# Items of at most 64 tokens with unsplit fp32 weights in column strips of TensorE

**Profiler page.** The page is one execution under the profiler, slowest core; times in us unless marked ns, Lnnn a source line. Parts: engine busy times, 40 slices in busy tenths (PEclk is TensorE's granted clock), DMA queues, the critical chain, the costliest instruction groups (busy, mean ns, idle before and its releaser), DMA issues.

```text
span 2203.0 us, 33791 instructions
## 1 busy us (share of the span) xinstructions
PE 2117.9 (96%) x10634; PEld 1764.7 (80%) x10635; DVE 1572.3 (71%) x1687; ACT 1336.2 (61%) x1532; POOL 365.3 (17%) x317
## 2 busy tenths in 40 slices
PE   7999999897899999999999999999999999999995
PEld 5889867897678888888888888888888888888884
DVE  4321189676677679799769999986776898677756
ACT  5111179444556567587657878775655777565745
POOL 1000000033411112122202121221111212111201
PEclk9999989998899999999999999999999999999998
DMA  5121300434798679799959999998777999767955
GB/s 204 58 77 58 115 1 1 172 116 130 174 370 307 215 237 374 258 360 380 350 197 362 373 378 372 379 364 269 241 233 234 338 378 366 244 226 247 329 179 191
DMA packets 267046, 543.01 MB, mean 246 GB/s; under 512 B 14725, under 2 KB 31391, under 8 KB 266896
## 3 DMA queue, kind: packets, MB, share of 16 engines
q1 hardware_dynamic: 248896, 490.48, 62.6%
q0 software_dynamic: 18096, 51.82, 9.7%
HBM read 501.78 MB, written 42.78 MB: 247 GB/s over the span
## 4 chain that ended last, share of the span: by engine, by line
PE 92%; DVE 3%; issue 2%; DMA 2%; ACT 1%; POOL 0%; SPq 0%; ACTq 0%; POOLq 0%; DVEq 0%
PE ps L765 87%; PE ps L1005 2%; PE ps L1012 2%; PE ps L897 1%; DMA weight_ring<-in_final_norm_g 1%; DMA weight_ring<-in_w_mix_in 0%; DVE m_max L1499 0%; DVE work L1538 0%; ACT weight_ring L1324 0%; PE ps L952 0%; DVE work L1551 0%; DVE hT_lo L1453 0%; DMA work<-normed_rows,idx_far 0%; DVE weight_ring L1804 0%; DMA expert_lists<-pay,dest_i 0%
## 5 line engine op out<-in xcount | busy, mean ns | idle before, releaser
L765 PE MATMUL ps<-hT_hi,hT_lo 128*128 128x512 f32 (+1 forms) x4256 | 1387.0, 390 | 3.5 <-DVE hT_lo L1749 2.5
L765 PEld LDWEIGHTS ps<-hT_hi,hT_lo 128*128 128x128 f32 x4256 | 798.0, 189 | 171.1 <-issue 9.4
L1253 ACT ACTIVATE hT_hi<-weight_ring 128x2048 fp32r<-128x2048 f32 x417 | 785.6, 1912 | 180.9 <-PE ps L765 122.0
L1728 DVE TENSOR_TENSOR slots_between<-weight_ring,hT_hi 128x2048 fp32r<-128x2048 f32 x245 | 552.0, 2284 | 111.7 <-ACT hT_hi L1253 111.4
L765 PE MATMUL ps<-slots_between,hT_lo 128*128 128x512 f32 x1344 | 524.9, 391 | 0.0
L1728 DVE TENSOR_TENSOR w_lo<-weight_ring,hT_hi 128x2048 fp32r<-128x2048 f32 x140 | 319.8, 2284 | 35.6 <-ACT hT_hi L1253 35.6
L765 PE MATMUL ps<-w_lo,hT_lo 128*128 128x512 f32 (+1 forms) x896 | 336.2, 375 | 0.0
L765 PEld LDWEIGHTS ps<-slots_between,hT_lo 128*128 128x128 f32 x1344 | 253.3, 188 | 54.2
L765 PEld LDWEIGHTS ps<-w_lo,hT_lo 128*128 128x128 f32 x896 | 169.4, 189 | 27.4
L651 POOL DMA_INDIRECT residual_rows<-work,idx_now x47 | 116.3, 2474 | 373.9 <-ACT work L1314 252.8
L645 POOL DMA_INDIRECT work<-normed_rows,idx_far x49 | 70.9, 1447 | 526.4 <-PE ps L1005 412.8
(11 more groups left out here) (275 smaller groups left out, 2475.8 us busy)
## 6 DMA issues: line engine op xcount, KB each, us to landing
weight_ring<-in_w_gate_up SPq DMA_DIRECT2D x280, 1024.0 KB, 10.4
weight_ring<-in_w_down SPq DMA_DIRECT2D x140, 1024.0 KB, 9.4
weight_ring<-in_w_mix_in SPq DMA_DIRECT2D x10, 1024.0 KB, 9.8
weight_ring<-in_x SPq DMA_DIRECT2D x8, 512.0 KB, 9.6
weight_ring<-in_w_mix_out SPq DMA_DIRECT2D x4, 1024.0 KB, 7.8
work<-in_x SPq DMA_DIRECT2D x8, 512.0 KB
residual_rows<-work SPq DMA_DIRECT2D x8, 512.0 KB
normed_rows<-work SPq DMA_DIRECT2D x8, 512.0 KB
```

Of the source, the lines that this page charges most:

```text
L765: return pe.matmul(o, l, r, start=first, stop=last)
L1253: act.activation(w_high_part(u), ring[:, home(u), :], ACT.Copy).then_inc(s["w_high_made"], 1)
L1728: dve.tensor_tensor(w_low_part(u), ring[:, home(u), :], w_high_part(u).bitcast(f32), ALU.subtract)\
```

**Starting point.**

| | before |
|---|---|
| median of three runs | 2203.67 us (2203.4 to 2204.79) |
| span of the profiled execution (its own time is not listed apart from the three: 2203.4, 2203.67, 2204.79) | 2203.0 us |
| busy share: PE, PEld, DVE, ACT, POOL | 96%, 80%, 71%, 61%, 17% |
| chain that ended last: PE, DVE, issue, DMA, ACT | 92%, 3%, 2%, 2%, 1% |
| line 765 (every matmul but the transposes) in that chain | 87% |
| mean granted clock of TensorE | 0.980 |
| weight units loaded for experts, 1 MB each | 280 gate/up and 140 down, so 35 items of 12 |
| scatters of item results | 47, one or two for each item but the last |
| SP's queue, 553 to 2150 us: waiting for TensorE | 1160.4 us |

**Reference program.**

```python
logits = h @ router_w + router_b
top_logit, top_idx = lax.top_k(logits, 4)
gates = softmax(top_logit)
# for each expert e, over the tokens that chose it:
gu = xb @ w_gate_up[e] + b_gate_up[e]          # 1024 -> 2048
gate, up = jnp.split(gu, 2, axis=-1)
gate = jnp.minimum(gate, 7.0)
up = jnp.clip(up, -7.0, 7.0)
act = (up + 1.0) * (gate * sigmoid(1.702 * gate))
y = (act @ w_down[e] + b_down[e]) * g          # 1024 -> 1024
# x = x + the sum of y over each token's 4 experts; out = rmsnorm(x)
```

**Change tried.** Items of at most 64 tokens go a separate way on all engines ("half" for 33 to 64 tokens, "quarter" for up to 32; `folds` is 2 or 4). TensorE multiplies the raw fp32 weights in the ring by raw fp32 token rows. The 512 columns of a unit are dealt to 2 strips of 64 or 4 strips of 32 array columns, with 256 or 128 moving columns each, and each strip writes its own partitions of one PSUM bank. The elementwise steps then act on 128 partitions by 256 or 128 columns, and the activation takes 2 or 1 transposes in place of 4. ACT and DVE make no high and low parts for such an item. POOL gathers and scatters 64 or 32 rows for it. The table of sizes is altered so that the first item never goes this way.

```diff
+FOLDS = {"half": 2, "quarter": 4}
+THIN = SHORT + 2
...
+        x_thin, a_thin = (r[:, :].rearrange("p (k b s t) -> p k b s t", k=KD, b=BLOCKS, s=2)[:, :, 0, 0, 0:SHORT] for r in (r_v, r_bias))
...
             with eng.If(size < P + 2):
-                body(("full",))
+                with eng.If(size < THIN):
+                    with eng.If(size < P // 4 + 2):
+                        body(("quarter",))
+                    with eng.Else():
+                        body(("half",))
+                with eng.Else():
+                    body(("full",))
...
+        def if_thin(eng, size, body, otherwise):
+            with eng.If(size < THIN):
+                body()
+            with eng.Else():
+                otherwise()
...
         def rows_of(kind):
-            return slice(0, P if kind == "full" else SHORT)
+            return slice(0, P if kind == "full" else P // FOLDS.get(kind, 2))
...
# POOL
-                                gather(0)
+                                if_thin(pool, size_far, lambda: gather(0, "short"), lambda: gather(0))
...
-                            scatter(0)
+                            if_thin(pool, size_now, lambda: scatter(0, "short"), lambda: scatter(0))
...
# TensorE
+            def turn_thin(c, folds):
+                for m in range(4 // folds):
+                    last = pe.transpose(ps[:, turn_bank(c, 0), P * m:P * m + P], up_b[:, 0, P * m:P * m + P], ident[:, :])
+                last.then_inc(s["a_turned"], 1)
+
+            def use_thin(it, u, folds):
+                side, c, half = UNITS[u]
+                few, cols = P // folds, HALF // folds
+                bank = ps[:, out_bank(side, c, 0, ("full",)), :]
+                raw = ring[:, home(u), :].rearrange("p (k n) -> p k n", k=4)
+                rows = a_thin if side == "d" else x_thin
+                pe.wait_ge(s_w[home(u)], arrived(u, it))
...
+                        for j in range(folds):
+                            mm(bank[few * j:few * j + few, 0:cols], picked[:, 0:few].bitcast(f32), mem_r[:, at + cols * j:at + cols * j + cols].bitcast(f32),
+                               True, False)
+                for kk in range(4):
+                    k = 4 * half + kk
+                    for j in range(folds):
+                        last = mm(bank[few * j:few * j + few, 0:cols], rows[:, k, 0:few], raw[:, kk, cols * j:cols * j + cols],
+                                  side == "d" and k == 0, k == KD - 1)
+                last.then_inc(s["w_used"], 1)
...
+            def thin_item(it, size_next, folds):
+                for u in range(6):
+                    use_thin(it, u, folds)
+                pe.wait_ge(s["a_made"], it * 2 + 2)
+                turn_thin(0, folds)
+                for u in range(6, 8):
+                    use_thin(it, u, folds)
+                pe.wait_ge(s["a_high"], it * 2 + 1)
+                turn_next(it, size_next, 0)
+                for u in range(8, 10):
+                    use_thin(it, u, folds)
+                turn_next(it, size_next, 1)
+                pe.wait_ge(s["a_made"], it * 2 + 3)
+                turn_thin(1, folds)
+                for u in range(10, SLOTS):
+                    use_thin(it, u, folds)
...
# ScalarE
+            def x_next(it):
+                act.wait_ge(s_xturned[0], it + 2)
+                act.activation(x_thin, ps[:, 6:8, :].rearrange("p b (k t) -> p (b k) t", t=P)[:, :, 0:SHORT], ACT.Copy).then_inc(s_xhigh[0], 1)
+
+            def high_next(it, size_next, us):
+                def pass_over():
+                    act.wait_ge(s["w_high_made"], it * 12 + (12 + us[0]))
+                    act.sem_inc(s["w_high_made"], len(us))
+                if_thin(act, size_next, pass_over, lambda: [high_unit(it + 1, u) for u in us])
...
+            def thin_item(it, size_next, kind):
+                last, folds = size_next is None, FOLDS[kind]
+                act.sem_inc(s["w_high_made"], 9)
+                for c in range(2):
+                    thin_sigmoids(it, c, folds)
+                    if c == 0:
+                        act.sem_inc(s["rest_made"], 4)
+                        a_copied(it, 0, folds)
+                if not last:
+                    if_thin(act, size_next, lambda: x_next(it), lambda: x_high(0, it + 1, "full"))
+                    pick_next(it)
+                a_copied(it, 1, folds)
+                if not last:
+                    by_second(act, size_next, lambda kind: x_high(1, it + 1, kind), lambda: act.sem_inc(s_xhigh[1], 1))
+                    high_next(it, size_next, (0, 1))
+                for c in range(2):
+                    thin_results(it, c, folds)
...
+                    high_next(it, size_next, (2,))
...
# VectorE: the table, then its own thin_item
+            link(dve.tensor_scalar(t1[:, 10:11], jj, 0.0, float(THIN), ALU.is_equal, ALU.mult))
+            dve.tensor_tensor(table_f[:, 2:3], t1[:, 4:5], t1[:, 10:11], ALU.max).then_inc(s["tab_f"], 1)
...
+            def thin_item(it, size_next, kind):
+                last, folds = size_next is None, FOLDS[kind]
+                dve.sem_inc(s["w_low_made"], 9)
+                for c in range(2):
+                    thin_products(it, c, folds)
+                dve.sem_inc(s["a_low"], 2)
+                dve.sem_inc(s["sum_made"], 6)
...
+                    x_low_next(it, size_next)
+                    by_second(dve, size_next, lambda kind: x_low(1, it + 1, kind), lambda: dve.sem_inc(s_xlow[1], 1))
+                    low_next(it, size_next, (0, 1))
+                for c in range(2):
+                    thin_results(it, c, kind)
...
+                    low_next(it, size_next, (2,))
```

More of the change, by code:

```diff
@@ L1013, in turn_a @@
                 last.then_inc(s["a_turned"], 1)
+            def turn_thin(c, folds):
[9 more added lines that the diff above has]
+                pe.wait_ge(s_w[home(u)], arrived(u, it))
+                if side == "d":
+                    pe.wait_ge(s["a_high"], it * 2 + (half + 1))
+                    if half == 0:
+                        pe.wait_ge(s["y_made"], it * 2 + 1)
+                else:
+                    if u == 0:
+                        pe.wait_ge(s["picked"], it + 1)
+                        pe.wait_ge(s_xhigh[0], it + 1)
+                    if half == 0:
+                        pe.wait_ge(s["silu_made"] if side == "g" else s["up_read"], it * 2 + 1)
+                        if c == 1:
+                            pe.wait_ge(s["y_made"], it * 2 + 1)
+                        at = (D if side == "u" else 0) + HALF * c
+                        for j in range(folds):
[7 more added lines that the diff above has]
+                last.then_inc(s["w_used"], 1)
@@ new lines, in turn_next @@
+            def turn_next(it, size_next, b):
+                if b == 0:
+                    with pe.If(size_next > 0):
+                        pe.wait_ge(s_gather[0], it * 16 + 32)
+                        turn_x(0)
+                else:
+                    with pe.If(size_next > P + 1):
+                        pe.wait_ge(s_gather[1], it * 16 + 32)
+                        pe.wait_ge(s_xlow[0], it + 2)
+                        turn_x(1)
+                    with pe.Else():
+                        pe.sem_inc(s_xturned[1], 1)
@@ L1053, in item @@
             def item(it, size_next, kinds):
+                if kinds[0] in FOLDS:
+                    thin_item(it, size_next, FOLDS[kinds[0]])
+                    return
                 for u in range(6):
@@ L1062, in item @@
                     use_unit(it, u, kinds)
[L1063 to L1066, removed]
+                pe.wait_ge(s["a_low"], it * 2 + 1)
+                turn_next(it, size_next, 0)
                 use_unit(it, 8, kinds)
@@ new lines, in pick_next, with thin_sigmoids @@
+            def pick_next(it):
+                expert = act.value_load(table[0:1, bass.ds(it + 2, 1)], min_val=0, max_val=EXPERTS - 1)
+                act.wait_ge(s["w_used"], it * 12 + (HI_SLOTS + 7))
+                pick_expert(bass.ds(expert, 1))
+            def thin_sigmoids(it, c, folds):
+                cols, place = HALF // folds, sig_b[:, 0, 0:HALF // folds]
+                act.wait_ge(s["w_used"], it * 12 + (HI_SLOTS + 4 * c + 2))
+                act.wait_ge(s["a_made"], it * 2 + (c + 1))
+                act.activation(place, ps[:, out_bank("g", c, 0, ("full",)), 0:cols], ACT.Relu, scale=-1.0, bias=limits[:, 0:1])\
+                    .then_inc(s["below_made"], 1)
+                act.wait_ge(s["below_made"], it * 2 + (c + 1))
+                act.activation(place, place, ACT.Sigmoid, scale=-ALPHA, bias=limits[:, 1:2]).then_inc(s["sig_made"], 1)
@@ new lines, in a_copied @@
+            def a_copied(it, c, folds):
+                act.wait_ge(s["a_turned"], it * 2 + (c + 2))
+                turned, to = ps[:, turn_bank(c, 0), 0:HALF // folds], a_thin[:, 4 * c:4 * c + 4, 0:P // folds]
+                if folds == 4:
+                    turned = turned.rearrange("p (j t) -> p j t", j=4)
```

(83 more changed lines are left out.)

**Predicted.** It took TensorE to bound the expert loop until weight loads become the limit. Six thin items x 9.5 us x 0.85 gave 48 us, less a few us for added branches: 2158 us, range 2105 to 2205.

**Outcome.** Slower: a run takes 13.2% more time than it did.

| | before | after |
|---|---|---|
| median | 2204.23 us (2203.4 to 2205.35, 4 runs) | 2492.85 us (2489.94 to 2501.04, 4 runs) |
| ratio | | 1.1316, 95% interval 1.1297 to 1.1334 |
| profiled execution | span 2203.0 us | its own time 2492.22 us, span 2490.6 us |
| mean granted clock of TensorE | 0.980 | 0.921 |

The changed kernel is 289 us slower. The page of after, parts 1 and 2: busy time with its share of the span and the instructions, then the granted clock and the DMA share in tenths over 40 slices.

The account below looks back on a forecast made before the run.

Parts of the forecast that it names:

- TensorE sets the pace: Expert loop: TensorE, busy 29.9 of 30 us, sets the end until weight loads limit; a one-block item takes 35.8 us.
- Strips run side by side: Gate and up products of thin items: column strips overlap, 0.11 or 0.055 us per instruction, 21 us for either form.
- A thin item takes about 26 us: Thin items: 21 us of products, some 2 of transposes and biases, 3 of bubbles; 9 to 10 us below 35.8.
- 80 to 90% count because the weights must still arrive: Weight loads: a row of thin items can't go much below 33 us each, so 80 to 90% of the gain counts.
- Six thin items, a guess: Expert loop: of 35 items, 22 with one block, 6 guessed thin, between 3 and 9.
- Less a few us for the added branches: Item loop: the added branches take a few us off the 48 us gain.
- The strongest way to the other side: Thin items: strips with different raw weights don't overlap, 48 us each, six bring 2275 us; chance of slower overall 0.12.

**Why the prediction was wrong.**

It forecast 2158 us, faster; the kernel took 2492.85 us against 2204.23 us. The main cause, shown by experiment: the change makes the program of the item loop longer than what ScalarE can keep, so the loop's instructions are fetched again at its turns, and ScalarE stands still there for 11 us and more. With all of the change's code but no item taking the thin way (the separate way for items of at most 64 tokens), the kernel took 2565.76 us: 362 us of loss from the code that stands in the loop and the tests around it. Code that never runs, added to ScalarE's loop alone, made the kernel before 251 us slower; added to TensorE's loop alone, 39 us (one run each). VectorE waits for nothing that the profile shows for 115 us in the changed kernel; its part was not tested alone. With the variant for a short second block and the four-strip form taken out, the loops of the changed kernel are about as long as in the kernel before, and the thin items saved 40.8 us: 2264.95 us, against 2305.75 us for the kernel before without that variant.

Point by point:

- **TensorE sets the pace, so shorter thin items shorten the run.** This held for the kernel before. After, TensorE idles for about 10 us at the turn of a one-block item (10.7 us in one of them), waiting for low parts that VectorE makes late, as ScalarE and VectorE themselves do nothing for 11 us and more. The item takes 48.2 us, not 35.8; the rest of the 12.4 us goes with the granted clock, which stood at 0.50, the 1.2 GHz level, for some 10 us from within that idle time on, where it had been 1.00.
- **Strips run side by side, at 0.11 us for each instruction of 256 columns and 0.055 us for each of 128.** Right, and for four strips too cautious: in two strips 768 instructions took 87.0 us, 0.113 us each, once the loops fitted (0.130 us each in the changed kernel, where the clock was lower at times), and in four strips 768 took 30.0 us in the changed kernel, 0.039 us each. The Trainium skill, page "TensorEngine Tiling (Array Packing)", section "Key Properties", says that different tiles can load weights and multiply in parallel; these two numbers agree.
- **A thin item takes about 26 us and saves 9 to 10, of which 80 to 90% count because the weights must still arrive.** Nearly, once the loops fitted: five of six thin items took 26.5 to 27.9 us, and the run got 6.8 us shorter for each of the six. The limit was the named one, but it showed in one of the six alone: with a DMA share of 1.05 it took 31.4 us, with TensorE idle for 5.9 us of it, and the item behind it took 38.9 us.
- **Six thin items, a guess.** There were five in the changed kernel.
- **"Less a few us for the added branches".** This is the step that failed. It priced the added program by what it executes, when the price lay in the length of the loop's code: 362 us in place of a few. The trace of before had the sign in its two instruction queues, which moved 54 packets for 33,791 executed instructions, and none between 640 and 2150 us: the loop then ran from what the engines held, and nothing in the prediction asked whether a loop nearly twice as long (on ScalarE about 495 instructions, where it had about 277) would.
- **The strongest way to the other side**, that strips don't overlap and a thin item costs 48 us, was not what happened. One-block items of the old kind did come to 48 us, but by refetched instructions; that the figures meet is chance.

The Trainium skill, page "Runtime: NRT & Kernel Launch", section "Instruction fetch mechanics", says that an engine's instruction memory is a small FIFO refilled in blocks, and that a taken branch to a target outside the window stalls the engine for a fetch of that block. The runs agree: the stall stands at the loop's turn, 11.1 us on ScalarE in the changed kernel, and packets on the instruction queues come with it. The page puts the memory at 512 instructions for most engines and the blocks at 16 KiB. Here a loop of about 277 instructions on ScalarE stayed and one of about 463, fewer than 512, did not, and its queue's packets were of 8 KB (1.56 MB in 190); on the length that fits and on the block's size the measurement decides. Where between 277 and 463 the edge lies was not tried.

By the 6.8 us saved with each thin item the five would bring the kernel to about 2170 us if its loops fitted; that is an estimate from the runs above, and no kernel with both the short second block and the thin items was made to fit.

**What to carry to other kernels.**

In a loop with branches, count the instructions of each engine's whole loop, variants that seldom run included, and look at the instruction queues of the page: packets that came all through the loop, with gaps put down to "issue" at its turn, meant here that the loop no longer fitted. A new variant can then cost every pass, so it has to pay for that or take the place of another variant. To price a loop that grows, add code that never runs to the kernel as it is and time that first.

**What the hardware showed.**

- Once ScalarE's loop didn't fit, five packets of 8 KB came at each turn, 40 KB for a loop of 463 instructions (29.6 KB), with 11.5 us of standstill. That is enough for all of the loop and not only for what sticks out, though one copy of the one-block item's code is about 62 of the 463 instructions.
- Instructions that are never executed cost 251 us of 2203 (one run of the kernel before with three copies of an item's code, never run, in ScalarE's loop).
- TensorE's loop, at 2440 instructions in place of 1689, refetched around three items of 35, those whose second block has 128 rows (21 of 27 added packets, 11.4 to 11.8 us longer each), and hardly at all in a row of one-block items (1 packet in 305 us); the whole cost was 39 us (one run).
- Four column strips of 32 took 0.039 us for an fp32 instruction of 128 columns, where the full width had taken 0.135 us in another phase of the kernel before: a factor of 3.5. Against half of the 0.219 us that an instruction of 256 columns took there at full width, an estimate, it is a factor of 2.8.
